# One stage for routing and experts in a hybrid decoder layer: weight casts beside the ranking, later passes' factors on VectorE, plain ranks for the first pass

## The chip, the cores and the metric

The kernel runs on one core of a Trainium2 chip, as one program with five engines that have an instruction stream each: TensorE (PE), VectorE (DVE), ScalarE (ACT), GpSimd (POOL) and SyncE (SP). They wait for one another by semaphores. The metric is the device time of one execution in microseconds, lower is better.

## The reference

One decoder layer: an input projection, three token mixers (Mamba-2, HGRN2, dilated attention), a merge with an output projection and a norm, and then a mixture of experts over 520 tokens (512 of the prompt, 8 samples) with a second norm. The change is in the mixture of experts alone:

```python
logits = (h @ router_w + router_b).astype(jnp.float32)
top_v, top_e = lax.top_k(logits, TOP_K)          # 4 of 32 experts
gates = jax.nn.softmax(top_v, axis=-1)
...
u = xe @ w1[e] + b1[e]                           # 1024 -> 2048
glu = jnp.minimum(u[..., ::2], SWIGLU_LIMIT)
lin = jnp.clip(u[..., 1::2], -SWIGLU_LIMIT, SWIGLU_LIMIT)
act = glu * jax.nn.sigmoid(SWIGLU_ALPHA * glu) * (lin + 1.0)
return act @ w2[e] + b2[e]                       # 1024 -> 1024
```

Each token's four results are added with its gates, then comes the norm.

## The kernel before

The layer is a row of stages. A stage is a block with one instruction stream for each engine; at its end all engines meet at a barrier and the stage's semaphores are cleared (`Stage.release`, L63). The last stages are `project_out` (norm and router logits), `route` (L2342), `experts` (L2502) and `combine` (L2758).

Every fp32 weight is used as two parts: ScalarE rounds a tile (`hi`, L2716), VectorE makes the residual (`lo`, L2663), and TensorE multiplies hi by hi, lo by hi and hi by lo. Weights come in tiles of 128 x 2048 (1 MB), from a ring of six raw tiles (`RAW`) into a ring of four rounded ones (`RING`). An expert takes 12 such units: eight for the first matrix (`up_unit`, L2606), four for the second (`down_unit`, L2615). Here and below a unit is 12 matmuls of 512 columns, and units are numbered through, so that number 8 is the first of the second expert.

`route` finds for each choice (token and rank of expert: 20 groups of up to 128 tokens, `NK` = 5 token tiles x 4 choices) its place in its expert's list. VectorE: logits with bias, top 8, one-hot choices `oh`, mask (L2443 to L2457). TensorE counts with triangular matmuls how many earlier tokens chose the same expert (L2409 to L2412). VectorE: the choice's `rank` (L2464); pass number `turn` and place `within` the pass (a pass holds 128 slots of an expert, four passes at most, L2465 to L2468); factors `val0` of the first pass and their product with the choices, `at_item` (L2471); comparison of `within` with 0..127, `at_rank` (L2474). TensorE adds 20 products of `at_rank` and `at_item` to get each slot's token and target row (L2424), VectorE turns them into indices (`slot_indices`, L2328), and GpSimd gathers the first expert's 128 token rows (L2397). GpSimd then makes `at_more` (L2400), the factors of passes two to four for all 20 groups, 7680 columns. VectorE finds the number of work items from the largest count (L2484 to L2490). Meanwhile SP issues the first expert's first six weight tiles (L2384), and ScalarE and VectorE split the bias rows of all experts into two parts, which SP stores to memory (L2386, L2387) for `bias_rows` (L2523) to fetch by expert.

`experts` starts with a lead-in for the first expert's first matrix. ScalarE casts tiles 0 to 3, rounds the turned rows (`rows_high`, L2720), then goes on with the casts. VectorE makes residuals 0 to 3, the rows' residual (`rows_low`, L2668), and then residuals 4 to 10, with the second batch of indices behind number 9 (L2690). TensorE: 6 filler matmuls (`busy`, L173), `rows_T` (transposes, L2586), bias (`up_bias`, L2600), units 0 to 7 with 20 matmuls of `at_rank` and `at_more` behind unit 6 (L2630), transposes of the next rows, 20 filler matmuls, and, behind VectorE's `clip` (L2672) and `product`, `activated_T` (L2593). Then the loop over `tail` = 31 further items: eight up units of the next expert, four down units of this one. What the loop waits for between engines is a semaphore for each residual (`s_lo`), each unit (`s_use`), each step of the rows and activations. SP issues tile p when residual p - 6 is done; ScalarE casts tile p when unit p - 4 is done.

## Time and profile before

| What | Value |
|---|---|
| Time, median of 3 runs | 2591.08 us (2583.37, 2591.08, 2598.64) |
| The profiled execution's own time | 2592.18 us |
| Its span, first to last instruction | 2590.3 us |
| Busy share of the span | TensorE 89%, VectorE 69%, ScalarE 52%, GpSimd 12% |
| Mean DMA rate | 238 GB/s |
| Start of `route`, first cast of `experts`, first unit, unit 8 | 1327.6, 1361.6, 1373.7, 1408.9 us |

The profile shows one execution. A timeline row has the start in us from the span's start, the time to the end of the last of the instructions that it merges, the engine, the line, the operation with output and inputs, the shape and the count, and in brackets idle time of the engine ahead of it with what ended it. "PEclk" is TensorE's granted clock as a share of full speed, 2.4 GHz; 0.5 is 1.2 GHz. Matmuls of fp32 operands without rounding show as two records each.

### The profile page before, as it was taken

To read this page: it belongs to the slowest core of one execution; us is meant where nothing else is said; L and a number is where in the kernel's file an instruction comes from. 1 tells how busy PE (TensorE), PEld (TensorE's weight loads), DVE (VectorE), ACT (ScalarE), POOL (GpSimd) and SP (SyncE) were. 2 spreads that over 40 slices of the span, in tenths; PEclk is the share of its full clock that TensorE was granted. 3 is DMA by queue.
4 is the path that set the end of the run, shared out by engine and by line. 5 is a ranking of instruction groups with operands and counts; after the bars stand their busy time and mean duration, and the time that the engine had idled before them with its cause. 6 is when DMAs were issued, how large, how long until landed. Compare 5 with 4: busy or idle time off the path is not lost. (4 is left out here: it accounts for less than half of the span.)

```text
span 2590.3 us, 36336 instructions
## 1 busy us (share of the span) xinstructions
PE 2317.7 (89%) x13736; PEld 2017.4 (78%) x13736; DVE 1788.2 (69%) x1625; ACT 1357.9 (52%) x1287; POOL 320.8 (12%) x195
## 2 busy tenths in 40 slices
PE   7988898698889898698968999999999999999975
PEld 7978787698767797698846888888888888888861
DVE  2246456569563454536467999999999999999966
ACT  2235454363342462133215777777777777777741
POOL 0001002035000000100230111111111111111110
PEclk9989998899987998798978999999999999999996
DMA  3312227661444634174236999999999999999955
GB/s 119 106 50 89 74 87 197 212 185 34 143 140 123 184 102 141 57 253 136 70 134 252 368 387 398 389 388 389 381 389 394 392 385 387 388 386 388 399 196 216
DMA packets 290092, 615.66 MB, mean 238 GB/s; under 512 B 23172, under 2 KB 183472, under 8 KB 256476
## 3 DMA queue, kind: packets, MB, share of 16 engines
q1 hardware_dynamic: 259276, 554.74, 58.8%
q0 software_dynamic: 9504, 34.61, 3.4%
q10 hardware_dynamic: 21216, 24.95, 2.8%
q8 instruction: 70, 1.15, 0.2%
q14 instruction: 26, 0.21, 0.0%
HBM read 550.25 MB, written 66.45 MB: 238 GB/s over the span
## 5 line engine op out<-in xcount | busy, mean ns | idle before, releaser
L2663 DVE TENSOR_TENSOR ew_lo<-ew_raw,ew_hi 128x2048 fp32r<-128x2048 f32 x384 | 870.4, 2286 | 90.2 <-ACT ew_hi L2716 87.1
L2716 ACT CAST ew_hi<-ew_raw 128x2048 fp32r<-128x2048 f32 x384 | 732.6, 1916 | 254.7 <-PE bank L2606 202.3
L411 PE MATMUL bank<-x_hi,p_hi 128*128 128x256 f32 (+1 forms) x1184 | 367.9, 311 | 86.2 <-DVE p_lo L389 61.9
L411 PE MATMUL bank<-x_lo,p_hi 128*128 128x256 f32 (+1 forms) x1184 | 354.2, 299 | 0.0
L411 PE MATMUL bank<-x_hi,p_lo 128*128 128x256 f32 (+1 forms) x1184 | 352.7, 298 | 0.0
L411 PEld LDWEIGHTS bank<-x_hi,p_hi 128*128 128x128 f32 x1184 | 245.4, 207 | 106.7 <-issue 75.3
L2606 PE MATMUL bank<-ew_hi,ex_hi 128*128 128x512 f32 x1024 | 278.6, 394 | 5.9 <-DVE ex_lo L2668 5.9
L2606 PE MATMUL bank<-ew_hi,ex_lo 128*128 128x512 f32 x1024 | 274.9, 390 | 0.0
L2606 PE MATMUL bank<-ew_lo,ex_hi 128*128 128x512 f32 x1024 | 274.0, 389 | 0.0
L411 PEld LDWEIGHTS bank<-x_lo,p_hi 128*128 128x128 f32 x1184 | 245.2, 207 | 2.1 <-issue 2.1
L411 PEld LDWEIGHTS bank<-x_hi,p_lo 128*128 128x128 f32 x1184 | 243.6, 206 | 0.0
L436 ACT COPY p_out<-bank 128x256 f32<-128x256 f32 (+1 forms) x140 | 52.0, 372 | 348.3 <-PE bank L411 347.6
L2606 PEld LDWEIGHTS bank<-ew_hi,ex_hi 128*128 128x128 f32 x1024 | 190.1, 188 | 51.9 <-issue 7.9
L2606 PEld LDWEIGHTS bank<-ew_hi,ex_lo 128*128 128x128 f32 x1024 | 192.8, 188 | 40.8
L2606 PEld LDWEIGHTS bank<-ew_lo,ex_hi 128*128 128x128 f32 x1024 | 192.6, 188 | 40.3
L2552 POOL COPY moe_small<-index 128x1 uint32 (+1 forms) x33 | 72.2, 2188 | 760.6 <-PE bank L2586 760.6
L2615 PE MATMUL bank<-ew_hi,act_hi 128*128 128x512 f32 x512 | 161.1, 396 | 3.6 <-DVE act_lo L2682 3.6
L2615 PE MATMUL bank<-ew_hi,act_lo 128*128 128x512 f32 x512 | 159.2, 392 | 0.0
L2615 PE MATMUL bank<-ew_lo,act_hi 128*128 128x512 f32 x512 | 158.6, 391 | 0.0
L389 DVE TENSOR_TENSOR p_lo<-p_raw,p_hi 128x1024 fp32r<-128x1024 f32 x74 | 95.5, 1300 | 35.8 <-ACT p_hi L385 35.0
L2615 PEld LDWEIGHTS bank<-ew_lo,act_hi 128*128 128x128 f32 x512 | 96.6, 189 | 21.0
L2615 PEld LDWEIGHTS bank<-ew_hi,act_lo 128*128 128x128 f32 x512 | 96.5, 188 | 20.5
(535 smaller groups left out, 3809.4 us busy)
## 6 DMA issues: line engine op xcount, KB each, us to landing
ew_raw<-in_moe_w SPq DMA_DIRECT2D x384, 1024.0 KB, 8.3
p_raw<-in_w_in SPq DMA_DIRECT2D x74, 512.0 KB, 4.0
columns<-p_out ACTq DMA_DIRECT2D x74, 260.0 KB, 2.1
pa_w_raw<-in_w_in SPq DMA_DIRECT2D x10, 1024.0 KB, 5.1
combine_arena<-choice_out SPq DMA_DIRECT2D x4, 2048.0 KB, 18.7
mg_gate<-columns SPq DMA_DIRECT2D x24, 260.0 KB, 4.5
cs_kv<-in_cache_kv_w SPq DMA_DIRECT2D x3, 2048.0 KB, 10.7
rows<-p_rows ACTq DMA_DIRECT2D x20, 256.0 KB
```

What stands on the lines that cost most here:

```text
L389: dve.tensor_tensor(self.m.p_lo[:, i % 3], self.m.p_raw[:, i % 3], self.m.p_hi[:, i % 3].bitcast(F32), ALU.subtract)\
L411: last = pe.matmul(out[:, 0:b - a], w[:, i % 3, k, :], x[:, k, a:b], start=(k == 0 and j == 0), stop=(k == KT - 1 and j == 2))
L436: act.copy(m.p_out[:, i % 3, a:b], out[:, 0:b - a]).then_inc(self.s_ev, 1)
L2552: pool.tensor_copy(itok, tokens[:, bass.ds(i, 1)]).then_inc(s_tok, 1)
L2606: last = pe.matmul(m.bank[:, n, :], x[:, k, :], w[:, p % RING, n * 512:(n + 1) * 512], start=False, stop=(k == KT - 1 and w is m.w_lo))
L2615: last = pe.matmul(m.bank[:, 4 + n, :], a[:, 2 * h + f, :], w[:, p % RING, c:c + 512], start=(h == 0 and f == 0 and a is m.act_hi and w is ...
L2663: dve.tensor_tensor(m.w_lo[:, p % RING, :], m.raw[:, p % RAW, :], m.w_hi[:, p % RING, :].bitcast(F32), ALU.subtract).then_inc(s_lo, 1)
L2716: act.copy(m.w_hi[:, p % RING, :], m.raw[:, p % RAW, :]).then_inc(s_hi, 1)
```

## The change

`route` and `experts` become one stage, `experts`, with no barrier between them; all the instructions of both stand in one block. In it:

- VectorE's `at_item` is made from the plain fields, ahead of the wait for the ranks, and `at_rank` for the first pass compares the plain `rank` with 0..127, in four instructions of five groups. Ranks of 128 and more match nothing there.
- The bias rows are split as 128 x 512 instead of 32 x 2048, and VectorE's part of that stands behind `at_rank`.
- ScalarE goes straight from the bias cast and the exponential to the weight casts. VectorE makes residual 0 behind the first indices, then `turn`, `within`, the count and the values, then the factors `at_more` on VectorE, for token tiles c = 1 to 4 and passes 1 to c alone (a choice in tile c has a rank under 128 (c + 1)): 384 c columns each. Then come the rows' residual and residuals 1 to 10; the comparisons of `within` for groups 4 to 19 stand behind residuals 3 and 6, the gates' sum behind residual 4. GpSimd's L2400 is gone.
- TensorE has 12 filler matmuls instead of 16 ahead of the sums of L2424, 40 instead of 6 ahead of `rows_T(1)`. The factor matmuls are 16 of 96 c columns, in bank 5, behind `rows_T(2)`; the 20 filler matmuls there are gone.
- VectorE's second batch of indices stands behind `activated_low(1)`; the wait for it (`s_ix` 4) and for the count (`s_cnt`) and the reading of the count stand just ahead of the loop on TensorE and GpSimd. SP reads the count behind tile 7.

The diff, cut to its core:

```diff
-        self.at_more = self.sb(ctx, "at_more", [128, NT * TOPK, 3 * (PASSES - 1), NE], B16)
+        self.at_more = self.sb(ctx, "at_more", [128, 10 * TOPK, 3, NE], B16)
+        self.b1 = self.sb(ctx, "b1_parts", [128, 3, 512])
...
-def route(nc, m, t, s_w, x1d, s_g, s_go):
...
+def more_items(m, c):
+
+    first = TOPK * (c * (c - 1) // 2)
+    return m.at_more[:, first:first + TOPK * c].rearrange("p (k q) f e -> p k q f e", q=c)
...
+def experts(nc, m, t, x1d, s_w, s_g, s_go):
...
+    b1d = nc.dram_tensor("bias_rows", [2, NE, 2 * FF], F32).ap()
+    b1_raw, b1h, b1l = (m.b1[:, i, :] for i in range(3))
...
-            sp.dma_start(b1r[:], t["moe_b1"][0]).then_inc(s_b1, 16)
-            for k in range(RAW):
-                sp.dma_start(tile_memory(m, k, False), up_tile(t, 0, k)).then_inc(s_w[k], 16)
-            sp.wait_ge(s_b1l, 1)
-            sp.dma_start(b1d[:, 0, :], b1h.bitcast(F32)).then_inc(s_b1s, 16)
-            sp.dma_start(b1d[:, 1, :], b1l.bitcast(F32)).then_inc(s_b1s, 16)
-            sp.wait_ge(s_b1s, 32)
...
-            pool.wait_ge(s_b, 2)
-            pool.tensor_tensor(m.at_more[:], oh_flat.unsqueeze(2).broadcast_to([128, NK, 3 * (PASSES - 1), NE]),
-                               bc(val.rearrange("p i q f -> p i (q f)"), NE), ALU.mult).then_inc(s_b, 1)
...
-            busy(pe, m, 4, 16)
-            pe.wait_ge(s_b, 1)
-            for i in range(NK):
-                R = TILES[i // TOPK][1]
-                if i % 8 == 0:
-                    pe.wait_ge(s_a, i // 8 + 1)
-                last = pe.matmul(m.bank[:, 3, 0:96], m.at_rank[0:R, i, :], m.at_item[0:R, i].rearrange("p f e -> p (f e)"),
-                                 start=(i == 0), stop=(i == NK - 1))
-            last.then_inc(s_t, 1)
...
-            dve.wait_ge(s_b1h, 1)
-            dve.tensor_tensor(b1l, b1r[:], b1h.bitcast(F32), ALU.subtract).then_inc(s_b1l, 1)
-            dve.wait_ge(s_rk, 1)
-            link(dve.tensor_tensor(pr, oh, m.bank[:, 1, 0:160].rearrange("p (c e) -> p c e", c=NT).unsqueeze(2).broadcast_to([128, NT, TOPK, NE]),
-                                   ALU.mult))
-            link(dve.tensor_reduce(rank, pr.rearrange("p c k e -> p (c k) e"), AX.X, ALU.add))
-            link(dve.tensor_scalar(turn, rank, float(SLOTS_E), None, ALU.is_ge))
-            for p in range(2, PASSES):
-                link(dve.scalar_tensor_tensor(turn, rank, float(p * SLOTS_E), turn, ALU.is_ge, ALU.add))
-            made(dve.scalar_tensor_tensor(within, turn, -float(SLOTS_E), rank, ALU.mult, ALU.add))
-            link(dve.tensor_tensor(at_pass, bmid(iota[:, 0:PASSES], NK), bc(turn, PASSES), ALU.is_equal))
-            link(dve.tensor_tensor(val0, fields, bc(at_pass[:, :, 0], 3), ALU.mult))
-            dve.tensor_tensor(m.at_item[:], oh_flat.unsqueeze(2).broadcast_to([128, NK, 3, NE]), bc(val0, NE), ALU.mult).then_inc(s_b, 1)
-            for i in range(0, NK, 8):
-                j = min(i + 8, NK)
-                dve.tensor_tensor(m.at_rank[:, i:j, :], bmid(iota, j - i), bc(within[:, i:j], 128), ALU.is_equal).then_inc(s_a, 1)
-            dve.tensor_tensor(val, fields.unsqueeze(2).broadcast_to([128, NK, PASSES - 1, 3]), bc(at_pass[:, :, 1:PASSES], 3), ALU.mult)\
-                .then_inc(s_b, 1)
...
-            dve.wait_ge(s_t, 1)
-            slot_indices(dve, link, s_ix, m, [m.bank[:, 3, 32 * f:32 * f + 32].unsqueeze(1) for f in range(3)], 0, NE, lg.rearrange("p c e -> p (c e)"))
...
-    return gates, counts, b1d
...
+            sp.dma_start(b1_raw, t["moe_b1"][0].rearrange("e (q n) -> (e q) n", n=512)).then_inc(s_b1, 16)
+            for k in range(RAW):
+                sp.dma_start(tile_memory(m, k, False), up_tile(t, 0, k)).then_inc(s_w[k], 16)
+            sp.wait_ge(s_b1l, 1)
+            for part, src in enumerate((b1h, b1l)):
+                sp.dma_start(b1d[part].rearrange("e (q n) -> (e q) n", n=512), src).then_inc(s_b1s, 16)
+            sp.wait_ge(s_b1s, 32)
...
+            sp.wait_ge(s_cnt, 1)
...
-            tail = pool.value_load(counts[0:1, 2:3], min_val=NE - 1, max_val=ITEMS - 1)
...
-            pool.wait_ge(s_ix, 2)
+            pool.wait_ge(s_ix, 4)
+            pool.wait_ge(s_cnt, 1)
+            tail = pool.value_load(counts[0:1, 2:3], min_val=NE - 1, max_val=ITEMS - 1)
...
-            busy(pe, m, 4, 6)
+            busy(pe, m, 4, 10)
...
+            busy(pe, m, 4, 12)
+            pe.wait_ge(s_items, 1)
+            for i in range(NK):
+                R = TILES[i // TOPK][1]
+                if i % 5 == 0:
+                    pe.wait_ge(s_a, i // 5 + 1)
+                last = pe.matmul(m.bank[:, 3, 0:96], m.at_rank[0:R, i, :], m.at_item[0:R, i].rearrange("p f e -> p (f e)"),
+                                 start=(i == 0), stop=(i == NK - 1))
+            last.then_inc(s_t, 1)
+            busy(pe, m, 4, 40)
...
+            pe.wait_ge(s_free, 1)
...
-                if k == 6:
-                    for i in range(NT * TOPK):
-                        R = TILES[i // TOPK][1]
-                        last = pe.matmul(m.bank[:, 4, 0:384], m.at_rank[0:R, i, :], m.at_more[0:R, i].rearrange("p f e -> p (f e)"),
-                                         start=(i == 0), stop=(i == NT * TOPK - 1))
-                    last.then_inc(s_more, 1)
             rows_T(2)
-            busy(pe, m, 5, 20)
+            pe.wait_ge(s_more_in, 1)
+            for c in range(NT - 1, 0, -1):
+                R = TILES[c][1]
+                for k in range(TOPK):
+                    last = pe.matmul(m.bank[:, 5, 0:96 * c], m.at_rank[0:R, TOPK * c + k, :],
+                                     more_items(m, c)[0:R, k].rearrange("p q f e -> p (q f e)"),
+                                     start=(c == NT - 1 and k == 0), stop=(c == 1 and k == TOPK - 1))
+            last.then_inc(s_more, 1)
...
-            pe.wait_ge(s_ix, 2)
+            pe.wait_ge(s_ix, 4)
+            pe.wait_ge(s_cnt, 1)
+            tail = pe.value_load(counts[0:1, 2:3], min_val=NE - 1, max_val=ITEMS - 1)
...
+            dve.tensor_tensor(gates, v8[:, :, 0:TOPK], bc(v8[:, :, 0], TOPK), ALU.subtract).then_inc(s_e, 1)
+            dve.tensor_tensor(m.at_item[:], oh_flat.unsqueeze(2).broadcast_to([128, NK, 3, NE]), bc(fields, NE), ALU.mult).then_inc(s_items, 1)
+            dve.wait_ge(s_m, 1)
+            dve.wait_ge(s_rk, 1)
+            link(dve.tensor_tensor(pr, oh, m.bank[:, 1, 0:160].rearrange("p (c e) -> p c e", c=NT).unsqueeze(2).broadcast_to([128, NT, TOPK, NE]),
+                                   ALU.mult))
+            link(dve.tensor_reduce(rank, pr.rearrange("p c k e -> p (c k) e"), AX.X, ALU.add))
+            for i in range(0, NK, 5):
+                dve.tensor_tensor(m.at_rank[:, i:i + 5, :], bmid(iota, 5), bc(rank[:, i:i + 5], 128), ALU.is_equal).then_inc(s_a, 1)
+            dve.wait_ge(s_b1h, 1)
+            dve.tensor_tensor(b1l, b1_raw, b1h, ALU.subtract).then_inc(s_b1l, 1)
+            dve.wait_ge(s_t, 1)
+            slot_indices(dve, link, s_ix, m, [m.bank[:, 3, 32 * f:32 * f + 32].unsqueeze(1) for f in range(3)], 0, NE, lg.rearrange("p c e -> p (c e)"))
+            dve.wait_ge(s_ct, 1)
+            made(dve.memset(cm[:, 1:2], 1.0))
+            dve.tensor_reduce(cm[:, 0:1], m.bank[:, 2, 0:32], AX.X, ALU.max).then_inc(s_free, 1)
+            dve.wait_ge(s_free, 1)
+            low(0, 1)
+            made(dve.tensor_scalar(turn, rank, float(SLOTS_E), None, ALU.is_ge))
+            seen()
+            for p in range(2, PASSES):
+                made(dve.scalar_tensor_tensor(turn, rank, float(p * SLOTS_E), turn, ALU.is_ge, ALU.add))
+                link(dve.scalar_tensor_tensor(cm[:, 1:2], cm[:, 0:1], float((p - 1) * SLOTS_E), cm[:, 1:2], ALU.is_gt, ALU.add))
+            link(dve.scalar_tensor_tensor(cm[:, 1:2], cm[:, 0:1], float((PASSES - 1) * SLOTS_E), cm[:, 1:2], ALU.is_gt, ALU.add))
+            made(dve.scalar_tensor_tensor(within, turn, -float(SLOTS_E), rank, ALU.mult, ALU.add))
+            made(dve.tensor_tensor(at_pass, bmid(iota[:, 1:PASSES], NK), bc(turn, PASSES - 1), ALU.is_equal))
+            made(dve.tensor_scalar(cm[:, 0:1], cm[:, 1:2], float(NE), None, ALU.mult))
+            link(dve.tensor_scalar(cm[:, 2:3], cm[:, 1:2], float(NE), -1.0, ALU.mult, ALU.add))
+            dve.tensor_copy(counts, cm).then_inc(s_cnt, 1)
+            link(dve.tensor_tensor(val, fields.unsqueeze(2).broadcast_to([128, NK, PASSES - 1, 3]), bc(at_pass, 3), ALU.mult))
+            for c in range(1, NT):
+                made(dve.tensor_tensor(more_items(m, c).rearrange("p k q f e -> p k (q f) e"),
+                                       oh[:, c].unsqueeze(2).broadcast_to([128, TOPK, 3 * c, NE]),
+                                       bc(val[:, TOPK * c:TOPK * c + TOPK, 0:c].rearrange("p k q f -> p k (q f)"), NE), ALU.mult))
+            rows_low(1)
+            for p in range(1, 11):
                 low(p, p + 1)
-                if p == 3:
-                    rows_low(1)
-                if p == 9:
-                    dve.wait_ge(s_more, 1)
-                    found = m.bank[:, 4, 0:384].rearrange("p (q f e) -> p q f e", f=3, e=NE)
-                    slot_indices(dve, linker(dve, s_ixs), s_ix, m, [found[:, :, f, :] for f in range(3)], NE, ITEMS - NE, m.route[:, 0:384])
+                if p == 4:
+                    dve.wait_ge(s_ee, 1)
+                    link(dve.tensor_reduce(gs, gates, AX.X, ALU.add))
+                    link(dve.reciprocal(gs, gs))
+                    link(dve.tensor_tensor(gates, gates, bc(gs, TOPK), ALU.mult))
+                if p in (3, 6):
+                    i, j = (4, 12) if p == 3 else (12, 20)
+                    made(dve.tensor_tensor(m.at_rank[:, i:j, :], bmid(iota, j - i), bc(within[:, i:j], 128), ALU.is_equal))
+            seen()
+            dve.sem_inc(s_more_in, 1)
...
+            dve.wait_ge(s_more, 1)
+            found = m.bank[:, 5, 0:384].rearrange("p (q f e) -> p q f e", f=3, e=NE)
+            slot_indices(dve, linker(dve, s_ixs), s_ix, m, [found[:, :, f, :] for f in range(3)], NE, ITEMS - NE, q[:, 0:384])
...
+            act.copy(ones, m.ones[:]).then_inc(s_k, 1)
+            act.wait_ge(s_b1, 16)
+            act.copy(b1h.bitcast(R32), b1_raw).then_inc(s_b1h, 1)
+            act.wait_ge(s_e, 1)
+            act.activation(gates, gates, ACT.Exp).then_inc(s_ee, 1)
...
+            act.wait_ge(s_cnt, 1)
```

## Rows read from the trace of the kernel before

**Rows 1.** Busy time by stretch, us (instructions), clock, DMA.
```profile
core 0: us, PE busy (x) PEld busy (x) DVE busy (x) ACT busy (x) POOL busy (x), PEclk, DMA share, GB/s
...
1340.00:1344.00 4.00, 1.35 (x20) 0.95 (x20) 3.90 (x9) 0.00 (x0) 0.00 (x0) 0.98 1.02 416
...
1373.60:1378.30 4.70, 4.64 (x12) 3.69 (x13) 0.01 (x1) 0.00 (x0) 0.00 (x0) 0.54 1.01 396
...
1505.00:2480.00 975.00, 975.00 (x4554) 802.58 (x4553) 906.23 (x472) 740.30 (x473) 158.64 (x112) 1.00 0.99 389
```

**Rows 2.** Waits, 1505 to 2480: total us, times, longest.
```profile
ACT ew_hi L2716 <- PE bank L2606: 168.7, 222, 0.8
```

**Rows 3.** Timeline of route: VectorE, TensorE, GpSimd.
```profile
1332.66 2.28 DVE L2460 TENSOR_TENSOR ew_lo<-b_rows,ew_hi 32x2048 fp32r<-32x2048 f32 x1
...
1336.56 0.18 DVE L2465 TENSOR_SCALAR route<-route 128x20 f32<-128x20 f32 x1
...
1338.06 2.16 DVE L2471 TENSOR_TENSOR at_item<-route_fixed,route 128x1920 bf16<-128x1920 f32 x1
1340.13 2.96 DVE L2474 TENSOR_TENSOR at_rank<-route_fixed,route 128x1024 bf16<-128x1024 f32 x3
...
1342.54 0.94 PE L2424 MATMUL bank<-at_item,at_rank 128*128 128x96 bf16 x12 [0.54 <-DVE at_rank L2474]
...
1344.41 0.18 DVE L2335 CAST index<-route 128x32 uint32<-128x32 f32 x1
...
1345.49 1.16 POOL L2397 DMA_INDIRECT xT<-x_rows,index  x1 [17.35 <-DVE index L2339]
1345.55 14.48 DVE L2487 SCALAR_TENSOR_TENSOR route<-route 128x1 f32<-128x1 f32 x4
1346.68 13.12 POOL L2400 TENSOR_TENSOR at_more<-route_fixed,route 128x7680 bf16<-128x7680 f32 x1
```

**Rows 4.** Timeline of the start of experts.
```profile
1361.46 1.16 SPq L2523 DMA_DIRECT2D ex_bias<-bias_rows  x4
...
1361.64 5.50 ACT L2716 CAST ew_hi<-ew_raw 128x2048 fp32r<-128x2048 f32 x3 [27.48 <-PEq L63]
...
1362.42 2.93 PE L173 MATMUL bank<-tri,ident 128*128 128x128 f32 x12 [18.94 <-PEq L63]
...
1363.58 8.90 DVE L2663 TENSOR_TENSOR ew_lo<-ew_raw,ew_hi 128x2048 fp32r<-128x2048 f32 x4 [3.09 <-DMA ex_bias<-bias_rows]
...
1372.39 1.22 DVE L2668 TENSOR_TENSOR ex_lo<-bank,ex_hi 128x1024 fp32r<-128x1024 f32 x1
...
1373.66 2.08 PE L2606 MATMUL bank<-ew_hi,ex_hi 128*128 128x512 f32 x4 [5.88 <-DVE ex_lo L2668]
```

**Rows 5.** Timeline ahead of the loop and its first units.
```profile
1398.42 0.29 DVE L2333 COPY route<-bank 128x128 f32<-128x128 f32 x1 [1.79 <-PE bank L2630]
...
1402.07 4.63 PE L173 MATMUL bank<-tri,ident 128*128 128x128 f32 x40
...
1402.59 1.22 DVE L2672 TENSOR_SCALAR xT<-bank 128x1024 f32<-128x1024 f32 x1
...
1407.42 1.09 PE L2593 MATMUL bank<-ident,xT 128*128 128x128 f32 x8 [0.72 <-DVE ex_lo L2668]
...
1408.88 1.20 PE L2606 MATMUL bank<-ew_hi,ex_hi 128*128 128x512 f32 x4
...
1409.61 1.22 DVE L2682 SCALAR_TENSOR_TENSOR act_lo<-bank,act_hi 128x1024 fp32r<-128x1024 f32 x1 [2.25 <-ACT act_hi L2728]
...
1411.75 1.07 PE L2606 MATMUL bank<-ew_hi,ex_hi 128*128 128x512 f32 x4
```

**Rows 6.** First six weight tiles (L2384): issue to landing.
```profile
DMA to landing us min/median/max: 7.1/9.1/15.4
```

**Rows 7.** Store of the bias residuals (L2387).
```profile
DMA to landing us min/median/max: 11.8/11.8/11.8
```

**Rows 8.** Gathers in experts (L2555).
```profile
DMA to landing us min/median/max: 4.5/6.5/7.7
```

More of the change, by code:

```diff
@@ L2499, in route @@
-    return gates, counts, b1d
-def experts(nc, m, t, x1d, b1d, counts, s_w, s_g, s_go):
+    q = m.route
+    rb = m.rt[:, 256:288]
+    fields = m.rt[:, 288:348].rearrange("p (i f) -> p i f", f=3)
+    iota = m.rt[:, 350:478]
+    oh = chosen(m)
+    oh_flat = oh.rearrange("p c k e -> p (c k) e")
+    lg = q[:, 0:160].rearrange("p (c e) -> p c e", c=NT)
+    v8 = q[:, 160:200].rearrange("p (c e) -> p c e", c=NT)
+    i8 = q[:, 200:240].bitcast(U32).rearrange("p (c e) -> p c e", c=NT)
+    if8 = q[:, 240:280].rearrange("p (c e) -> p c e", c=NT)
@@ L2504, in experts @@
+    pr = q[:, 280:920].rearrange("p (c k e) -> p c k e", c=NT, k=TOPK)
+    rank, turn, within = q[:, 920:940], q[:, 940:960], q[:, 960:980]
+    at_pass = q[:, 980:1060].rearrange("p (i q) -> p i q", q=PASSES - 1)
+    val = q[:, 1080:1320].rearrange("p (i q f) -> p i q f", q=PASSES - 1, f=3)
+    gs = q[:, 1380:1385]
+    cm = q[:, 1386:1389]
+    mask, stri, ones = m.route16[:, 0:160], m.route16[:, 160:288], m.route16[:, 288:416]
     ybuf = nc.dram_tensor("choice_out", [TOPK * T + SLOTS_E, D], F32).ap()
@@ new lines, in made, with seen, link @@
+            def made(ins):
+                ins.then_inc(s_v, 1)
+                done[0] += 1
+            def seen():
+                dve.wait_ge(s_v, done[0])
+            def link(ins):
+                made(ins)
+                seen()
+            link(dve.memset(lg[:, NC], 0.0))
+            made(dve.tensor_tensor(lg[:, 0:NC], m.bank[:, 0, 0:128].rearrange("p (c e) -> p c e", c=NC), bmid(rb, NC), ALU.add))
+            made(dve.tensor_tensor(lg[0:TS, NC], m.bank[0:TS, 0, 128:160], rb[0:TS], ALU.add))
@@ new lines, in _ @@
+            seen()
+            for c in range(NT):
+                made(dve.max(v8[:, c], lg[:, c]))
+            seen()
+            for c in range(NT):
+                made(dve.max_index(i8[:, c], v8[:, c], lg[:, c]))
+            seen()
+            link(dve.tensor_copy(if8, i8))
+            link(dve.tensor_tensor(oh, iota[:, 0:NE].unsqueeze(1).unsqueeze(1).broadcast_to([128, NT, TOPK, NE]), bc(if8[:, :, 0:TOPK], NE),
+                                   ALU.is_equal))
+            link(dve.tensor_reduce(pr[:, :, 0], oh.rearrange("p c k e -> p c e k"), AX.X, ALU.add))
@@ L2691, in _ @@
+            seen()
+            dve.sem_inc(s_more_in, 1)
             dve.wait_ge(s_use, 8)
```

134 lines of the change are left out of this document (28 added, 106 removed).

## Prediction

> **What bounds the kernel now.** I read the stretches of the span first. From 1505 to 2480 us the experts' loop keeps TensorE busy for all 975.00 us at full clock (1.00) [rows 1]. The waits in that stretch say who is held up: ScalarE, which rounds the weights, waits for TensorE to free a ring slot, 222 times for 168.7 us in all [rows 2]. So TensorE sets the loop's pace, although the DMA share there is 0.99. Nothing in the loop's body is edited. What the change can win or lose is therefore the moment at which the loop's first unit (number 8, the second expert's first) starts, now 1408.88 [rows 5], and the speed at which it starts. I call this moment E, and whatever comes after it moves along.
>
> The timeline before E shows three losses. First, VectorE builds pass factors ahead of the rank comparisons, so the indices are written at 1344.59 and the gather is issued at 1345.49 [rows 3]. Second, from 1345.55 VectorE sits for 14.48 us in four instructions of one column each, beside GpSimd's product of 13.12 us (L2400) that began at 1346.68 [rows 3], and only then the stage ends. Third, ScalarE's first cast is at 1361.64, VectorE's four residuals run from 1363.58 to 1372.39, the row residual ends at 1373.61, and TensorE begins at 1373.66 [rows 4]. The clock in the unit that follows is 0.54 [rows 1]. The six weight tiles landed 7.1 to 15.4 us after issue [rows 6], so they waited some 15 us for their casts.
>
> **Part 1: indices and gather earlier.** The plain product of choices and fields (at_item, 2.16 us) moves into the place of the bias residual (2.28 us, which held VectorE while the ranks were made), so the ranks are ready 0.1 us earlier than 1336.56: 1336.4 [rows 3]. The rank comparisons follow at once. They have the same 2560 columns as before (2.96 us) in four instructions instead of three, say 3.1 us: 1339.5. TensorE ended its sums 0.4 us after the last comparison (1342.54 + 0.94 = 1343.48 against 1340.13 + 2.96 = 1343.09) [rows 3], so they are now done at 1339.9. The bias residual is now 512 columns on 128 partitions, a quarter of 2.28, 0.6 us: it ends at 1340.1, and it delays the indices by 0.2. From there 0.6 us (three instructions of about 0.2) to the first indices: 1340.7. The gather was issued 0.9 us after its indices, so now 1341.6. Landings of gathers in the loop took 4.5 to 7.7 us [rows 8]: 1346.1 to 1349.3.
>
> **Part 2: what waits for the gather.** TensorE fills with 40 matmuls (80 records) from 1339.9. At full clock 40 records took 4.63 us [rows 5], so 9.3 us; at half clock 12 took 2.93 [rows 4], so 19.5 us. Here the clock was 0.98 from 1340 to 1344 [rows 1], after nearly the same work, so I take full clock: 1349.2. That covers the gather's whole span of landings. Then eight transposes 1.1 us [rows 5], the rounding of 1024 columns about 0.9 (half of 1.83, a third of the 5.50 us of three casts [rows 4]) and 0.2 for handing over, and the row residual 1.22: it ends at 1352.6.
>
> VectorE must also have reached that residual. After the indices (seven instructions of about 0.2) and the count's maximum it takes the first weight residual at 1341.9, 2.3 us: 1344.2. The first weights landed no earlier than 7.1 us after the stage's first issues, about 1335 [rows 6], so the cast beside the ranking is done by about 1337. Thirteen small instructions of about 0.2 us follow (turns, passes, count, values): 1346.8. The factors of the later passes now take 384 columns for each tile number c, 3840 in all instead of the 7680 of GpSimd, at the pace of at_item (2.16 us for 1920 columns [rows 3]) 4.3 us: 1351.1. With the row residual 1352.3, which is 0.3 us behind the cover of the filler. I take 1352.6. If either path is late, the other has no more than that in reserve.
>
> The bias rows have a path of their own on SP's queue. The stores were given out when their residual ended (1334.94 [rows 3]) and took up to 11.8 us [rows 7], to about 1347, behind the weight tiles. Now they are given out at 1340.2; they land between 1347 and 1352, SP then issues four loads (1.16 us [rows 4]) and they land in some 2 us: 1350 to 1355. SP holds tiles 6 and 7 back behind this; tile 6 is needed only when three units are done. A late bias delays unit 0 by up to 2.5 us, which costs nothing as long as VectorE, below, is later than TensorE.
>
> GpSimd is weighed as follows. One-column instructions of VectorE lasted as long as GpSimd's product, 14.48 against 13.12 us [rows 3]; without that product I charge nothing for it.
> The Trainium skill, "SBUF — State Buffer", section "Who interferes with whom", says that VectorE and GpSimd share a port pair as an exclusive lock, and that a VectorE instruction with two SBUF inputs contends with a GpSimd one that reads SBUF: the trace agrees (14.48 beside 13.12 us). The same rule speaks against this change: the gather's instruction now meets weight residuals with two SBUF inputs, 2.3 us each; by it the gather could land at 1351.6 at the latest and the gain would be 13.4 us.
>
> **Part 3: first expert.** From 1352.6 VectorE makes ten more residuals. Four took 8.81 us back to back (1363.58 to 1372.39 [rows 4]), 2.20 each: 22.0. Between them lie two comparisons of 1024 columns (1.2 each by 2.96 us for 2560) and the gates' three small instructions, 0.6: together 25.0, to 1377.6. TensorE's eight units of 2.7 to 2.9 us (1408.88 to 1411.75 [rows 5]) end near 1375, at most 1377.3 with a cold start (2.2 us, below), so VectorE is the later one: TensorE's 20 factor matmuls of 384 columns and VectorE's second indices no longer stand within the units. The 16 narrower matmuls wait for low(10) and lie beside the clipping, at no cost. From the clip's start to the end of the activations' residual it was 8.24 us (1402.59 to 1410.83 [rows 5]); from 1377.6 this ends at 1385.9.
>
> **Part 4: before the loop, what is added.** The second indices (seven instructions at 0.32 us [rows 5], 2.2 us) now stand behind that residual, and TensorE, GpSimd and the bias rows of the loop wait for them. TensorE then reads the count. In the stage before, SP, which reads nothing first, issued at 1361.46 and TensorE, which reads, started at 1362.42 [rows 4]: 0.96 us; bounds 0 (read ahead) to 0.96, and I take 0.96, the only row. Bias matmuls take 0.4 (1408.51 to 1408.88 [rows 5]). The filler of 20 (4.63 us) that kept TensorE busy in this gap is gone. So TensorE rests for most of 1375 to 1390, longer than between its filler's end at 1365.35 and 1373.66 [rows 4], after which the clock stood at 0.54 for 4.70 us [rows 1]. I charge half clock: transposes +1.1, bias matmuls +0.3, the loop's first unit 4.70 x 0.46 = 2.2 us. The bound below is 0, if the clock holds.
>
> **Sum.** 1385.9 + 1.1 + 2.2 + 0.96 + 0.7 = 1390.9 for E against 1408.88: -18.0, and +2.2 for the cold unit: 15.8 us gained. By segments: the row residual ends 21.0 us earlier (1373.61 to 1352.6), the stretch to the clip shrinks by 3.9 (28.98 to 25.1), and the hand-over to the loop, with the cold unit, grows by 9.1 (from 6.3 to 15.4). The profiled execution took 2592.18 us, so 2576.4; the median of the runs shown is 1.1 us lower. I forecast 2576.
>
> **Rivals.** (a) *The cover fails:* the filler meets a half clock (19.5 us instead of 9.3, so +10.2: 2586.6), or the gather, sharing the engines with the weight tiles, needs their 15.4 us [rows 6]: it lands at 1357, +7.8: 2584. For it: the weights are still moving at 1341.6. Against it: the clock row of 0.98 and no gather over 7.7 us in a loop with a DMA share of 0.99. (b) *The hand-over is cheaper:* the clock holds over the gap and the count is read ahead, 3.6 + 0.96 = 4.6 us more: 2571.8. Against it: the 0.54. (c) *Slower:* the loop falls to the DMA's pace. Its 31 rounds of 12 units give 372 units; the gain is gone if a unit grows by 15.8 / 372 = 0.042 us (1.5% of 2.72), and 2605 is reached at twice that and a little more, 0.077. It decides from the point where a tile lands later than ScalarE wants it, which would turn the waits on TensorE [rows 2] into waits on transfers. For it: a DMA share of 0.99. Against it: the loop's instructions and transfers stay as they were, and ScalarE waits 0.76 us at each of those waits for TensorE. (d) *The moved work does not show:* if low(0) alone runs ahead and the factors on VectorE take twice as long (8.6 us, the nearest bound being GpSimd's 13.12), the row residual ends 4.0 us later: 2580.
>
> **How the numbers follow.** My forecast with (d) as its weak edge (2573 to 2582): 0.57; (a): 0.22; (b): 0.17; (c): 0.04. Half a per cent is 13 us, about what a measurement of this kernel can tell from no change, and the three runs lie up to 8 us from their median. The forecast's 15.8 us clears 13 by little: I count 0.43 of its 0.57 as faster, nearly all of (b) with 0.16 and 0.03 of (a): 0.62. The rest of these is no difference, 0.34; slower is (c), 0.04. The range takes (b) less the scatter, 2571.8 - 8 = 2564, and (a) with part of it, 2590.
>
> **What would show it.** Right: no GpSimd instruction of over 3 us and no VectorE one-column instruction of over 0.3 us in 1327 to 1400; first cast before 1337; the gather issued near 1341.6; unit 0 near 1353 and E near 1391; clock 1.0 in the filler and 0.5 at E; a loop of the same length. Wrong: the filler lasting 15 us or more, TensorE waiting for the gather or for bias rows at unit 0, a loop whose length changed, or VectorE not being the last engine ahead of the clip.

## The result, and the profile after

| | Before | After |
|---|---|---|
| Median, us (6 executions each, side by side) | 2592.98 (2583.37 to 2598.64) | 2571.36 (2568.54 to 2581.06) |
| The profiled execution, us | 2592.18 | 2568.69 |
| Its span, us | 2590.3 | 2566.9 |

The ratio is 0.9917, with a 95% interval of 0.9897 to 0.9936: 21.5 us less, 16.6 to 26.7. The forecast was 15.8 us less than the profiled execution; the median is 4.6 us below the predicted 2576.

To compare two traces I use three pieces of the span. The *mask* is the start of the cast of the mask on VectorE (L2457 before, L2625 after); nothing ahead of it computes anything else than before. The *lead* runs from there to the start of unit 10, the third unit of the loop, since the first may start cold. The *rest* is what follows. The timeline of the kernel before has both ends of its lead (columns as in [rows 3]):

```profile
1332.15 0.32 DVE L2457 CAST route<-route 128x160 bf16<-128x160 f32 x1
...
1414.47 1.07 PE L2606 MATMUL bank<-ew_hi,ex_hi 128*128 128x512 f32 x4
```

The timeline of the changed kernel, from the mask to unit 10:

```profile
1325.51 0.32 DVE L2625 CAST route<-route 128x160 bf16<-128x160 f32 x1
...
1326.40 1.90 ACT L2701 CAST ew_hi<-ew_raw 128x2048 fp32r<-128x2048 f32 x1 [0.23 <-DMA ew_raw<-in_moe_w]
...
1329.61 3.03 DVE L2634 TENSOR_TENSOR at_rank<-route_fixed,route 128x640 bf16<-128x640 f32 x4
...
1333.11 9.20 PE L174 MATMUL bank<-tri,ident 128*128 128x128 f32 x80
...
1334.75 1.16 POOL L2437 DMA_INDIRECT xT<-x_rows,index  x1 [13.10 <-DVE index L2340]
...
1339.28 4.36 DVE L2657 TENSOR_TENSOR at_more<-route_fixed,route 128x384 bf16<-128x384 f32 x4
...
1342.72 1.09 PE L2475 MATMUL bank<-ident,xT 128*128 128x128 f32 x8 [0.41 <-DMA xT<-x_rows,index]
...
1344.44 0.51 PE L2489 MATMUL bank<-ex_bias,ex_pick 2*128 2x512 f32 x4 [0.63 <-DMA ex_bias<-bias_rows]
1344.89 1.23 DVE L2583 TENSOR_TENSOR ex_lo<-bank,ex_hi 128x1024 fp32r<-128x1024 f32 x1 [1.25 <-ACT ex_hi L2705]
...
1346.17 1.19 PE L2495 MATMUL bank<-ew_hi,ex_hi 128*128 128x512 f32 x4 [1.22 <-DVE ex_lo L2583]
...
1369.16 2.29 DVE L2578 TENSOR_TENSOR ew_lo<-ew_raw,ew_hi 128x2048 fp32r<-128x2048 f32 x1 [0.31 <-ACT ew_hi L2701]
...
1371.37 1.22 DVE L2587 TENSOR_SCALAR xT<-bank 128x1024 f32<-128x1024 f32 x1
...
1376.19 1.97 PE L2482 MATMUL bank<-ident,xT 128*128 128x128 f32 x8 [3.63 <-DVE ex_lo L2583]
...
1382.20 0.23 DVE L2340 CAST index<-route 128x128 uint32<-128x128 f32 x1
...
1383.63 0.80 PE L2489 MATMUL bank<-ex_bias,ex_pick 2*128 2x512 f32 x4 [5.47 <-issue]
...
1384.36 2.08 PE L2495 MATMUL bank<-ew_hi,ex_hi 128*128 128x512 f32 x4
...
1391.79 1.07 PE L2495 MATMUL bank<-ew_hi,ex_hi 128*128 128x512 f32 x4
```

The first cast stands 0.89 us behind the mask; before it stood 29.5 us behind it (1361.64 less 1332.15) [rows 4]. No instruction of one column waits any more, as four did for 14.48 us [rows 3]. Unit 0 starts 20.66 us behind the mask instead of 41.51. The lead is 66.28 us instead of 82.32: **16.0 us less**.

The gather is issued 9.2 us behind the mask instead of 13.3, but it lands only 0.7 us earlier, 17.16 us behind the mask instead of 17.85. From issue to landing, before (L2397) and after (L2437):

```profile
DMA to landing us min/median/max: 4.5/4.5/4.5
```

```profile
DMA to landing us min/median/max: 7.9/7.9/7.9
```

Stretches of the changed kernel (columns as in [rows 1]):

```profile
1346.20:1350.50 4.30, 4.30 (x13) 3.39 (x14) 4.30 (x3) 0.00 (x0) 0.00 (x0) 0.63 0.80 292
1376.00:1384.00 8.00, 2.34 (x12) 1.87 (x12) 3.81 (x10) 2.91 (x2) 0.00 (x0) 0.50 0.41 168
1384.30:1389.00 4.70, 4.70 (x16) 3.70 (x13) 1.32 (x1) 0.00 (x0) 0.00 (x0) 0.57 0.47 131
1480.00:2455.00 975.00, 975.00 (x4563) 803.47 (x4562) 907.26 (x475) 740.30 (x474) 160.11 (x112) 1.00 0.99 389
```

Unit 0 and unit 8 both start near half clock (0.63, 0.57), and in 8 us of the gap ahead of unit 8 TensorE is busy for 2.34, at 0.50. The loop is what it was [rows 1], and so is its largest wait that counts [rows 2]:

```profile
ACT ew_hi L2701 <- PE bank L2495: 168.7, 222, 0.8
```

So the profiled pair moved by 23.4 us (2590.3 to 2566.9): 16.0 in the lead, 6.6 by an earlier mask, 0.7 in the rest. The next section shows what the 6.6 is.

### The profile page after: what moved, and what is told of

Same layout as the page of the kernel before. It is cut to its first block and busy times, and to the rows that moved or that the text cites. A ratio compares the mean times of both kernels' runs of the same rounds, so it can differ in the third digit from the quotient of the medians.

```text
span 2566.9 us, 36352 instructions
## 1 busy us (share of the span) xinstructions
PE 2314.4 (90%) x13752; PEld 2017.0 (79%) x13752; DVE 1778.5 (69%) x1631; ACT 1356.3 (53%) x1287; POOL 306.6 (12%) x194
## 6 DMA issues: line engine op xcount, KB each, us to landing
combine_arena<-choice_out SPq DMA_DIRECT2D x4, 2048.0 KB, 16.9
```

## Experiments

All kernels are the changed one with the edit shown, unless said. One row for each profiled execution; the clock is that of 800 to 900 us, in stages that no edit touches.

| Kernel | Mask at | Clock 800 to 900 | Unit 0, from mask | Unit 8, from mask | Lead | Rest |
|---|---|---|---|---|---|---|
| before | 1332.15 | 0.87 | 41.51 | 76.73 | 82.32 | 1175.8 |
| changed | 1325.51 | 0.89 | 20.66 | 58.85 | 66.28 | 1175.1 |
| again | 1334.96 | 0.86 | 21.66 | 59.19 | 66.34 | 1174.9 |
| factors_gpsimd | 1328.42 | 0.89 | 20.86 | 65.50 | 73.13 | 1175.1 |
| before_factors_vector | 1329.21 | 0.89 | 32.21 | 65.47 | 71.06 | 1173.8 |
| casts_after_gather | 1335.62 | 0.84 | 29.40 | 66.92 | 73.82 | 1174.8 |
| factors_first | 1340.01 | 0.79 | 24.87 | 62.18 | 69.55 | 1175.0 |
| six_fillers | 1328.98 | 0.86 | 21.60 | 59.11 | 66.42 | 1175.0 |
| factors_first_six | 1328.18 | 0.90 | 21.97 | 59.50 | 66.57 | 1175.1 |
| fillers | 1329.41 | 0.89 | 20.79 | 57.82 | 63.40 | 1175.1 |
| indices_ahead | 1339.77 | 0.82 | 20.85 | 53.81 | 62.07 | 1175.6 |
| ahead_and_fillers | 1331.48 | 0.83 | 20.42 | 53.09 | 58.71 | 1175.5 |
| best | 1339.05 | 0.79 | 19.31 | 51.72 | 57.27 | 1174.5 |
| before_count_one_input | 1339.70 | 0.80 | 40.90 | 76.41 | 82.0 | 1176.0 |

The rest varies by 2.2 us, the mask by 14.5, the lead by what was edited. I judge edits by the lead, each by that of one execution.

**again: the changed kernel, nothing edited.**

> The changed kernel once more. I measure the lead, from the start of the mask's cast in the routing to the start of the third unit of the loop (number 10): 82.3 us before, 66.3 after in the two profiles, 16.0 less; the routing began 6.6 us earlier in the profile after, ahead of any edit. Theory S: the 6.6 us are scatter of the stages ahead of the change; the lead is 66 +- 1 again, the begin of the routing lies anywhere between 1318 and 1329, and the ratio over more runs comes nearer to 0.9938 (16 us). Rival: something of the change makes the stages ahead faster too; the routing begins near 1321 again and the ratio stays at 0.9917.

Lead 66.34 us, ratio 0.9924 (0.9901 to 0.9947; median 2573.85 against 2593.72). The lead repeats within 0.1 us while the mask moved by 9.5. Its parts agree less well: the 40 fillers took 10.83 us instead of 9.20, unit 0 and the clip began 1.0 us later from the mask, and the activations' transposes took 1.34 us instead of 1.97, which gave most of that back. So a difference of less than 1 us between two leads is not put down to an edit below. The routing began at 1330.5, a little later than expected, and not near 1321 again. The 6.6 us ahead of the lead are scatter: before_count_one_input, which up to the mask is the kernel before, has its mask 7.6 us later than that one did. The three kernels in two stages have it at 1329.2 to 1339.7, the others at 1325.5 to 1340.0. Stretches of 100 us of the kernel before and then of before_count_one_input (columns as in [rows 1]):

```profile
800.00:900.00 100.00, 84.95 (x585) 74.59 (x585) 33.75 (x47) 34.64 (x50) 0.53 (x1) 0.87 0.58 166
```

```profile
800.00:900.00 100.00, 86.16 (x544) 75.94 (x545) 28.90 (x41) 29.74 (x45) 0.53 (x1) 0.80 0.53 150
```

TensorE is granted 0.80 instead of 0.87 there and gets 544 matmuls done instead of 585. Over the table, the three runs at 0.79 or 0.80 have the mask at 1339 to 1340, the five at 0.89 or 0.90 at 1325.5 to 1329.4; between these the order is loose (0.82 with 1339.8, 0.83 with 1331.5).

**factors_gpsimd: the factors back on GpSimd,** the 3840 columns made twice, which is as much as the 7680 of before, while VectorE goes on with its residuals.

```diff
+            pool.wait_ge(s_val, 1)
+            for again in range(2):
+                for c in range(1, NT):
+                    last = pool.tensor_tensor(more_items(m, c)...
...
-            for c in range(1, NT):
-                made(dve.tensor_tensor(more_items(m, c)...
```

> The factors of the later passes go back to GpSimd inside the one stage, the 3840 columns done twice so that GpSimd works about 13 us as it did before. Theory L (a VectorE instruction with two SBUF inputs stands still while GpSimd reads SBUF): residual 1 cannot start until GpSimd's products end, some 13 us after the values; VectorE falls back by 6 us, lead 70 to 73. Rival (the 14.48 us before came from something else): VectorE gains the 4.4 us of its products, TensorE does not wait, lead 65 to 66.5.

Lead 73.13, 6.9 more, just above what was expected. The timeline:

```profile
1342.30 21.30 POOL L2443 TENSOR_TENSOR at_more<-route_fixed,route 128x384 bf16<-128x384 f32 x8 [3.48 <-DVEq L2666]
...
1349.14 8.73 DVE L2588 TENSOR_TENSOR ew_lo<-ew_raw,ew_hi 128x2048 fp32r<-128x2048 f32 x3
...
1357.80 3.16 DVE L2677 TENSOR_TENSOR at_rank<-route_fixed,route 128x1024 bf16<-128x1024 f32 x1
1360.88 4.86 DVE L2588 TENSOR_TENSOR ew_lo<-ew_raw,ew_hi 128x2048 fp32r<-128x2048 f32 x1
```

GpSimd takes 21.30 us for the columns that took 13.12 in one product [rows 3]: 7.1 us for the first four products, with no VectorE instruction of two SBUF inputs beside them, and 14.1 us for the second four, with residuals beside them. Three residuals take 8.73 us instead of 6.69, one 4.86 instead of 2.29, a comparison 3.16 instead of 1.22: 6.6 us in all, and the clip begins 6.7 us later. The theory was not quite it: residual 1 did not wait for all the products but began between two of them, and from there on each engine waited out one instruction of the other.

**before_factors_vector: the kernel before, with that part alone.** GpSimd's product goes, four products of VectorE and 16 factor matmuls come; two stages, casts and ranks stay.

```diff
-            pool.tensor_tensor(m.at_more[:], oh_flat.unsqueeze(2).broadcast_to([128, NK, 3 * (PASSES - 1), NE]),
...
+            for c in range(1, NT):
+                made(dve.tensor_tensor(more_items(m, c)...
```

> One part alone: the kernel before, still in two stages, with the factors of the possible pairs on VectorE (16 matmuls of 96 c columns) instead of GpSimd's product. Theory P: the routing stage ended with GpSimd's product at 1360 and now ends with VectorE's products 9.3 us earlier; 1.6 us more from fewer factor columns on TensorE behind unit 6; lead 71.5 instead of 82.3, ratio near 0.996. Rival (the casts beside the ranking carry the gain): lead above 78.

Lead 71.06, 11.3 us less than before; ratio 0.9949 (0.9931 to 0.9966). So 11.3 of the 16.0 us come with this part. Unit 0 begins 9.3 us earlier; 1.6 more come from fewer factor columns on TensorE behind unit 6 (1.92 us instead of 3.52), and 0.4 from a faster unit 0 (4.44 us instead of 4.84). (520 tokens make five passes of 128 slots, so the 7680 columns were those of four later passes, two to five.) The four instructions of one column now take 0.74 us, the factors 4.37:

```profile
1342.66 0.74 DVE L2490 SCALAR_TENSOR_TENSOR route<-route 128x1 f32<-128x1 f32 x4
...
1343.88 4.37 DVE L2495 TENSOR_TENSOR at_more<-route_fixed,route 128x384 bf16<-128x384 f32 x4
```

**casts_after_gather: the casts wait until the gather has landed.**

```diff
         def _(act):
...
+            act.wait_ge(s_g, 16)
```

> The changed kernel, but ScalarE starts its weight casts only when the gather has landed, about where the stage's end left them before. Theory B (without casts beside the ranking VectorE's residual 0, its factors and the rows' rounding all move): rows' residual 6 to 11 us later, lead 73 to 77. Rival (the casts are covered anyway, as the first unit waits for the gather): lead 66 to 68.

Lead 73.82, 7.5 more, at the low end of what was expected. Four casts run back to back, the first residual waits for them, and the rows' residual starts 28.1 us behind the mask instead of 19.4:

```profile
1352.99 7.30 ACT L2701 CAST ew_hi<-ew_raw 128x2048 fp32r<-128x2048 f32 x4 [16.71 <-DMA xT<-x_rows,index]
...
1355.00 2.29 DVE L2578 TENSOR_TENSOR ew_lo<-ew_raw,ew_hi 128x2048 fp32r<-128x2048 f32 x1 [10.12 <-ACT ew_hi L2701]
...
1363.75 1.22 DVE L2583 TENSOR_TENSOR ex_lo<-bank,ex_hi 128x1024 fp32r<-128x1024 f32 x1
```

**factors_first: plain ranks undone.** `turn`, `within` and the first pass's values stand ahead of `at_item` and `at_rank` again; the two later groups of comparisons fall away.

```diff
-            dve.tensor_tensor(m.at_item[:], oh_flat...bc(fields, NE), ALU.mult).then_inc(s_items, 1)
...
+            link(dve.tensor_scalar(turn, rank, float(SLOTS_E), None, ALU.is_ge))
...
+            dve.tensor_tensor(m.at_item[:], oh_flat...bc(val0, NE), ALU.mult).then_inc(s_items, 1)
...
-                dve.tensor_tensor(m.at_rank[:, i:i + 5, :], bmid(iota, 5), bc(rank[:, i:i + 5], 128), ALU.is_equal)...
+                dve.tensor_tensor(m.at_rank[:, i:i + 5, :], bmid(iota, 5), bc(within[:, i:i + 5], 128), ALU.is_equal)...
```

> The changed kernel with the plain ranks undone: turn, place and first factors before at_item and at_rank as in the kernel before, and without the two later comparisons. Theory R (the way from ranks to gather sets the first unit): indices 2.7 us later, first unit 1.2 to 2.7 us later, lead 67.5 to 69.0. Rival (the gather waits for the weight tiles on the DMA engines and lands at the same time anyway): first unit where it was, lead 65.9 to 66.5.

Lead 69.55, 3.3 more, a little above what was expected. But the gather isn't why: it was issued 2.65 us later, took 5.3 us instead of 7.9, and landed 17.1 us behind the mask, where it landed in the changed kernel at 17.2. What came late are the 40 fillers, which began 2.65 us later and took 11.39 us, at a clock of 0.79:

```profile
1350.26 11.39 PE L174 MATMUL bank<-tri,ident 128*128 128x128 f32 x80
1351.89 1.16 POOL L2439 DMA_INDIRECT xT<-x_rows,index  x1 [15.73 <-DVE index L2340]
...
1361.48 1.04 PE L2477 MATMUL bank<-ident,xT 128*128 128x128 f32 x8
```

**six_fillers: 6 instead of 40 ahead of the first transposes,** to see what the 40 bring.

```diff
-            busy(pe, m, 4, 40)
+            busy(pe, m, 4, 6)
```

> The changed kernel with 6 filler matmuls instead of 40 ahead of the row transposes. Theory F (the filler keeps the clock up and costs nothing, since the gather lands 0.4 us behind its end): transposes 2.0 instead of 1.1 us at half clock, unit 0 cold, lead 67.2 to 67.8. Rival (the filler is no use, as the clock falls in unit 0 anyway): lead 66.0 to 66.5.

Lead 66.42, the rival's value. But the rival's reason does not hold: the first transposes run at half clock (1.97 us), unit 0 starts 0.9 us later, and the clip begins 1.0 us later. What makes up for it comes behind the clip: the activations' transposes took 1.20 us in this run instead of 1.97.

```profile
1375.87 1.22 DVE L2587 TENSOR_SCALAR xT<-bank 128x1024 f32<-128x1024 f32 x1
...
1380.70 1.20 PE L2482 MATMUL bank<-ident,xT 128*128 128x128 f32 x8 [3.62 <-DVE ex_lo L2583]
```

The unedited repeat shows the same exchange, a clip 1.0 us later and transposes of 1.34 us. So the 40 fillers may be worth up to 1 us up to the clip; at the loop no gain from them can be seen.

**factors_first_six: both of the last two edits,** to tell the plain ranks from the fillers.

> Plain ranks undone, as in factors_first, and 6 filler matmuls instead of 40. In factors_first the indices came 2.65 us later and the gather landed 5.3 us after its issue instead of 7.9, at the same moment after the mask as in the changed kernel (17.2 us); the 40 fillers, which began later and partly at half clock, ended 4.3 us behind it. Theory G (the landing of the gather is set by the weight tiles ahead of it, so that plain ranks and fillers bought nothing): lead 66.0 to 67.0. Rival (the later indices do delay the first unit): lead 68.5 to 69.5.

Lead 66.57, within 0.3 us of the changed kernel (its activations' transposes took 1.43 us, 0.5 less) and within 0.2 of six_fillers, which differs from it in the ranks alone. This is a balance: unit 0 begins 0.4 us later than in six_fillers, but VectorE is also rid of the two later comparisons, and before its last residuals it waits up to 0.43 us each for a cast. The gather is issued 2.64 us later from the mask and takes 5.7 us:

```profile
1340.06 1.16 POOL L2439 DMA_INDIRECT xT<-x_rows,index  x1 [15.72 <-DVE index L2340]
...
1345.82 1.97 PE L2477 MATMUL bank<-ident,xT 128*128 128x128 f32 x8 [4.46 <-DMA xT<-x_rows,index]
```

So the earlier issue bought nearly nothing: with six tiles ahead the gather lands 16.9 to 17.6 us behind the mask whether it is issued at 9.2 or at 11.9, and in the kernel before, issued at 13.3, at 17.85.

**fillers: TensorE kept busy ahead of unit 8.**

```diff
+            busy(pe, m, 4, 15)
             activated_T(1)
+            busy(pe, m, 4, 16)
```

> The changed kernel with 15 filler matmuls ahead of the activations' transposes and 16 behind them, in the gap in which TensorE rested. Theory C (the gap costs a half clock): transposes 1.09 instead of 1.97 us, bias matmuls 0.5 instead of 0.8, first unit 2.8 instead of 4.7; lead 63.2, 3.1 less than 66.3. Rival: the fillers themselves run at half clock, take 7 us each and delay the transposes; lead 67 to 70.

Lead 63.40, 2.9 less: transposes 1.09 us instead of 1.97, bias matmuls 0.51 instead of 0.80, first unit 2.86 instead of 4.69. That is the price of the cold hand-over. In the time (0.9923, 0.9899 to 0.9947) it can't be seen.

**indices_ahead: `activated_low(1)` moved behind the second indices on VectorE,** and TensorE's reading of the count ahead of the transposes.

```diff
+            pe.wait_ge(s_cnt, 1)
+            tail = pe.value_load(counts[0:1, 2:3], min_val=NE - 1, max_val=ITEMS - 1)
             activated_T(1)
...
-            pe.wait_ge(s_cnt, 1)
-            tail = pe.value_load(counts[0:1, 2:3], min_val=NE - 1, max_val=ITEMS - 1)
...
-            activated_low(1)
...
+            activated_low(1)
```

> The changed kernel with VectorE's second indices ahead of the activations' residual (VectorE rested 3.1 us there) and TensorE's reading of the count ahead of the activations' transposes. Theory H (the hand-over of part 4 is paid in full): 2.1 us of indices and 1.2 us between their end and the bias matmuls go; the cold clock stays; lead (mask to unit 10) 63.0 against 66.3. Rival (TensorE's rest is covered by something else, a bias row or the rows' residual): lead 65.5 to 66.5.

Lead 62.07, 4.2 less, and more than the 3.3 expected. Unit 8 begins 5.0 us earlier: the second indices end 4.2 us earlier, as they no longer wait for the activations' residual, and from their end to the bias matmuls it is 0.33 us instead of 1.19. Units 8 and 9 then take 0.8 us longer; unit 8, of 5.29 us, runs at a clock of 0.50 throughout.

**ahead_and_fillers: both,** with 15 fillers ahead of the transposes.

> Both: the second indices and the count's reading ahead, and 15 filler matmuls ahead of the activations' transposes. Theory: the clock stays at full and the hand-over shrinks to the transposes, 1 us and the bias matmuls; lead 59.0, 7.3 less than the changed kernel. Rival: the loop then starts before VectorE and ScalarE are ahead, and unit 11 or 12 waits for its residual, which gives 2 us or more back behind unit 10.

Lead 58.71, 7.6 less than the changed kernel: the two add up (2.9 and 4.2), with 0.5 us over. The timeline:

```profile
1378.11 3.58 PE L174 MATMUL bank<-tri,ident 128*128 128x128 f32 x30
1381.91 1.09 PE L2482 MATMUL bank<-ident,xT 128*128 128x128 f32 x8 [0.21 <-DVE ex_lo L2584]
...
1384.13 0.51 PE L2489 MATMUL bank<-ex_bias,ex_pick 2*128 2x512 f32 x4 [1.13 <-DVE index L2340]
...
1384.57 1.21 PE L2495 MATMUL bank<-ew_hi,ex_hi 128*128 128x512 f32 x4
```

Its ratio is 0.9929 (0.9916 to 0.9943).

**best: the same, two weight tiles moved behind the bias rows,** so that the gather meets four tiles and not six; 26 fillers instead of 40.

```diff
-            for k in range(RAW):
+            for k in range(4):
                 sp.dma_start(tile_memory(m, k, False), up_tile(t, 0, k)).then_inc(s_w[k], 16)
...
+            for k in range(4, RAW):
+                sp.dma_start(tile_memory(m, k, False), up_tile(t, 0, k)).then_inc(s_w[k], 16)
```

> ahead_and_fillers, with four weight tiles instead of six issued ahead of the bias rows and 26 filler matmuls instead of 40 ahead of the row transposes. Theory G: with fewer tiles ahead the gather lands 4.5 to 5.5 us after its issue instead of 7.9; VectorE's factors, 18.1 us after the mask, then set the rows' residual, 1.2 us earlier; lead 57.5 against 58.7. Rival (tiles 4 and 5 come too late for ScalarE): units 4 or 5 wait, lead above 59.5.

Lead 57.27, 9.0 below the changed kernel. The gather lands 5.0 us after its issue, and now the factors' end sets the rows' residual:

```profile
1348.29 1.16 POOL L2439 DMA_INDIRECT xT<-x_rows,index  x1 [13.09 <-DVE index L2340]
1348.35 2.29 DVE L2581 TENSOR_TENSOR ew_lo<-ew_raw,ew_hi 128x2048 fp32r<-128x2048 f32 x1
...
1352.81 4.36 DVE L2660 TENSOR_TENSOR at_more<-route_fixed,route 128x384 bf16<-128x384 f32 x4
1353.32 1.10 PE L2477 MATMUL bank<-ident,xT 128*128 128x128 f32 x8 [0.59 <-DMA xT<-x_rows,index]
```

Its time is 2571.80 (ratio 0.9916, 0.9903 to 0.9930): no faster than the changed kernel's that can be told. 9.0 us are 0.35% and should have shown. In the profiled execution they went into the late mask, 13.5 us later than the changed kernel's, with the clock of 800 to 900 us at 0.79. Whether the other executions of this kernel had it too, and why, no run tells; it stays open. So no version is claimed to beat the changed one in time.

**before_count_one_input: the kernel before, the count by instructions with one input from SBUF,** to see whether only those with two wait for GpSimd.

```diff
-                link(dve.scalar_tensor_tensor(cm[:, 1:2], cm[:, 0:1], float(p * SLOTS_E), cm[:, 1:2], ALU.is_gt, ALU.add))
+                link(dve.tensor_scalar(over[:, p:p + 1], cm[:, 0:1], float(p * SLOTS_E), None, ALU.is_gt))
```

> The kernel before with VectorE's four count instructions made with one SBUF input each (a comparison into a column of its own, then one sum), GpSimd's product left as it is. Theory L (two SBUF inputs are what waits for GpSimd): they end within 2 us of their start, about 15 us after the mask, beside the product; the stage still ends with the product, lead 81.5 to 82.3. Rival (any VectorE instruction waits while GpSimd works): one of them takes 13 us again.

The theory fell as it was put. The comparisons ended before the product began, so they tell nothing; but the first instruction that began behind the product's start, a cast of three columns with one input, waited it out:

```profile
1353.13 0.72 DVE L2488 TENSOR_SCALAR route<-route 128x1 f32<-128x1 f32 x4
...
1354.27 13.12 POOL L2401 TENSOR_TENSOR at_more<-route_fixed,route 128x7680 bf16<-128x7680 f32 x1
1354.33 13.10 DVE L2492 CAST work<-route 128x3 int32<-128x3 f32 x1
```

Lead 82.0, as before. The Trainium skill, "SBUF — State Buffer", section "Who interferes with whom", counts casts among the instructions that, if their operands meet its conditions, can take the port pair shared with GpSimd; this row agrees, with 13.10 us.

## Why the prediction came out so, step by step

Times of the changed kernel are put on the scale of before by adding the 6.64 us between the masks.

- **What bounds.** Held. The loop has 975.00 of 975.00 us and 168.7 us of the same wait; all that counts is when it begins.
- **Part 1, instructions.** Held: comparisons end at 1339.3 (1339.5 forecast), gather issued at 1341.4 (1341.6).
- **Part 1, what it is worth: missed.** The prediction took over the landing times of the loop's gathers, 4.5 to 7.7 us, as a range that starts at the issue. The gather took 7.9 us here and 7.7 to 8.1 in the seven other runs that issue it at the same moment with six tiles ahead; issued 2.6 us later it took 5.3 or 5.7, issued as before 4.5, and at the early moment with two tiles fewer ahead 5.0. As best moves two weight tiles behind the gather and no other transfer ahead of it, the traffic of these tiles is what holds the landing, and issuing earlier lengthens the wait. That the sum held all the same is in part luck: it took the filler's end, 1349.2, as what the transposes wait for, and the gather came at 1349.3. Undoing the plain ranks costs 0.3 us once the fillers don't stand in the way (0.8 if the 0.5 that the transposes saved in that run are added), less than parts of the lead vary in the unedited repeat.
- **Part 2, "that covers the gather's whole span of landings": missed by 0.4 us.** The filler lasted 9.20 us (9.3) at full clock, but the transposes were released by the gather (0.41 us of idle time). The first cast began at 1333.0, ahead of the 1335 that the prediction took as the earliest landing of weights. The filler's end was 0.25 us ahead of the forecast, so these two misses leave 0.2 us: the rows' residual ended at 1352.8 (1352.6). The factors, 4.36 us (4.3), ended at 1350.3, 0.8 ahead of the forecast. The bias rows, too, kept TensorE idle for 0.63 us, at no cost, since unit 0 then waited 1.22 us for the rows' residual. Waits for the gather and for bias rows were named as signs of being wrong; both showed, and both were small.
- **The rule of the Trainium skill weighed there** ("SBUF — State Buffer", "Who interferes with whom"). The prediction stretched it: the same section says that in a probe `tensor_copy` held up a DMA that GpSimd issues and `tensor_tensor`, the residuals' operation, did not. The rows agree. The gather's instruction took 1.16 us, as in [rows 3], with a residual of two SBUF inputs beginning 0.06 us behind it; in the kernel best it landed after 5.0 us beside such a residual. The 2.3 us that the prediction weighed did not show. Where GpSimd's product ran beside residuals, in factors_gpsimd, the rule and the rows agree.
- **Part 3, the speed of unit 0: missed, at little cost.** I took warm units with 2.2 us as the bound. Unit 0 lasted 4.30 us at a clock of 0.63. TensorE and ScalarE thereby drew level with VectorE, which waited 0.31 us for a cast at its last residual. The last unit ended at 1376.5, inside the bound of 1377.3, and the clip began at 1378.0 instead of 1377.6.
- **Part 4.** The activations' residual ended at 1387.1 (1387.0), the second indices at 1389.1 (1389.2). From them to the bias matmuls it was 1.20 us: the 0.96 taken for reading the count, called the upper bound, was too small by 0.2. The half clock was right: transposes 1.97 us, +0.9 (+1.1), first unit 4.69, +1.8 (+2.2). Unit 8 starts at 1391.0 (1390.9).
- **The sum** of 15.8 us is 16.0 in the trace. By segments, the rows' residual ended 20.9 us earlier (21.0), the stretch to the clip shrank by 3.7 (3.9), and the hand-over with the cold unit grew by 8.5 (9.1). (The prediction's own moments give 25.0 for its stretch of 25.1 and 15.5 for its hand-over of 15.4; the sum is the same.) The time fell by 21.5, in the second comparison by 19.9; the trace shows no more than 16.0 and 0.7 from the change. The rest is luck, as far as these runs show: there is the scatter ahead of the mask, and nothing else in the traces that would fill it. The interval of the second comparison, 13.7 to 25.7 us, takes in 16.0; that of the first ends just above it, at 16.6.
- **Rivals.** (a) no: the filler kept its clock and the gather missed its cover by 0.4, not by 7.8. (b) no in the changed kernel, where the clock stood at 0.50, but it names what the hand-over cost: the runs put 2.9 us on the clock and 4.2 on the order of indices and count. (c) no: the loop is unchanged. (d) no: the factors took 4.36 us, not 8.6.

By parts: factors off GpSimd are worth 11.3 us alone and 6.9 when undone at the end, the casts beside the ranking 7.5 when undone; they overlap, so they don't add up to 16.0. The plain ranks and the 40 fillers bring less than 1 us, if anything. Of the 8.5 us by which the hand-over to the loop grew, ahead_and_fillers takes 7.6 back.

## What to carry to other kernels

Look for work on GpSimd beside small VectorE instructions: if the small ones last as long as GpSimd's big one, moving that work to VectorE for only what is needed can pay for itself. Before you issue a gather earlier, see what lies ahead of it on the DMA engines, since it may land at the same moment anyway. When stages are joined, count what stood between them and now stands in the chain, and what kept TensorE's clock up there; and when stages ahead of an edit scatter by more than the edit moves, measure from a mark behind them.
